# Four picks of 32 tokens in one gather transfer, mixed by 128x32 blocks in four column positions

## What was changed

A batch is now four picks, and the tiles come one after the other. Transfer number a of a batch brings four picks of the 32 tokens 32a to 32a+31: partition 32k+t holds pick k of token t. So the picks and the gates of a group, which VectorE finds with a token on each partition, are turned by 16 small matmuls into PSUM and copied from there. The token rows are written four times over the partitions, in eight steps of 16 matmuls for each tile, where eight transposes stood. The mixing block is 128x32 (a 0/1 pattern scaled for each partition), and its product goes to 32 partitions of the sum, one of four column positions of TensorE. The number of transfers, their bytes and the number of mixing matmuls are as before. Slots are released by batch, four at a time.

```diff
     for j in range(3 * KH + LATE):
-        JOBS_AT.setdefault(4 + 7 * j // 4, []).append(...)
+        JOBS_AT.setdefault(2 + 7 * j // 8, []).append(...)
...
-    PICKS, BATCH, GROUPS = H * K, 2, 2 * NT * PEER_H // 2
+    PICKS, GROUPS = H * K, NT * PEER_H
...
         def tile_of(g):
-            return 2 * (g // (2 * H)) + g % 2
+            return g // H
...
                     if n >= RING:
-                        pool.wait_ge(spent, n - RING + 1)
+                        pool.wait_ge(spent, (n - RING) // BATCH + 1)
...
+                def turn(g, scored, parts=(0, 1)):
...
+                    for a in range(FAN):
+                        for kk in range(FAN):
+                            o = ps[PART * kk:PART * kk + PART, 5, 0:2 * K].rearrange("p (s c a) -> p s c a", s=2, a=FAN)
+                            src = own_pick[:, g % 2].rearrange("p s (c k) -> p s c k", k=FAN)
+                            last = nc.tensor.matmul(o[:, n0:n1, :, a], ident[:, PART * a:PART * a + PART], src[:, n0:n1, :, kk],
+                                                    start=True, stop=True)
+                    last.then_inc(turned, len(parts))
...
+                def rows(i, step):
+                    banks = ROW_BANKS[i]
...
+                    if step >= len(banks):
+                        pe.wait_ge(r_out, 8 * i + step - len(banks) + 1)
+                    a, c = step // 2, step % 2
+                    bank = banks[step % len(banks)]
+                    for k in range(4 * c, 4 * c + 4):
+                        src = hn[:, k, i * P + PART * a:i * P + PART * (a + 1)]
+                        for kk in range(FAN):
+                            last = nc.tensor.matmul(ps[PART * kk:PART * (kk + 1), bank, (k % 4) * P:(k % 4 + 1) * P], src, ident[:],
+                                                    start=True, stop=True)
+                    last.then_inc(r_ps, 1)
...
+                def mixing(b):
+                    i, j = place(b)
+                    pe.wait_ge(diagonal, BATCH * (b + 1))
+                    for c in range(2):
+                        for a in range(FAN):
+                            slot = (b * BATCH + a) % RING
+                            last = nc.tensor.matmul(ps[PART * a:PART * a + PART, BANK[i] + c], block_of[:, b % BLOCKS, a],
+                                                    ring[:, slot, D + 512 * c:D + 512 * (c + 1)],
+                                                    start=False, stop=j + BATCH == PICKS, skip_group_check=True)
+                    last.then_inc(spent, 1)
...
-                scores(0)
+                scores(0, 0)
                 pe.wait_ge(scaled, 1)
-                rows(0, 0)
-                rows(1, 2)
+                for step in range(6):
+                    rows(0, step)
                 query(2)
+                turn(0, 1, (0,))
+                turn(0, 1, (1,))
                 query(3)
-                pe.wait_ge(r_out, 4)
+                for step in range(6, 8):
+                    rows(0, step)
+                pe.wait_ge(r_out, 8)
                 residual(0)
                 residual(1)
-                scores(1)
+                scores(1, 1)
                 query(4)
                 query(5)
-                scores(2)
+                turn(1, 2)
+                scores(2, 2)
+                scored = 3
                 for b in range(BATCHES):
-                    i, j = place(b)
+                    if b % PER == 3 and b // PER + 2 < GROUPS:
+                        turn(b // PER + 2, scored)
+                    i = b // TILE
+                    if b % TILE == TILE - 1 and i + 1 < NT:
+                        for step in range(3):
+                            rows(i + 1, step)
+                    if b % TILE == 0 and i >= 1:
+                        for step in range(3, 8):
+                            rows(i, step)
...
+                def rows_out(i, step):
+                    a, c = step // 2, step % 2
+                    if i >= 1:
+                        act.wait_ge(dotted, PICKS * i - FAN + a + 1)
+                    act.wait_ge(r_ps, 8 * i + step + 1)
+                    bank = ROW_BANKS[i][step % len(ROW_BANKS[i])]
+                    act.activation(hr[:, a, 512 * c:512 * (c + 1)], ps[:, bank], ACT.Copy).then_inc(r_out, 1)
...
-                        act.activation(diag[:, b % DIAGS, x], ident[:], ACT.Copy, scale=mix[:, b % DIAGS, x:x + 1]).then_inc(diagonal, 1)
+                        act.activation(block_of[:, b % BLOCKS, x], spread[:], ACT.Copy, scale=mix[:, b % BLOCKS, x:x + 1]).then_inc(diagonal, 1)
...
+                def picks_taken(g):
+                    i, h = tile_of(g), head_of(g)
+                    dve.wait_ge(turned, 2 * g + 1 if g == 0 else 2 * g + 2)
+                    dve.tensor_copy(pick[:, i, h * K:(h + 1) * K], ps[:, 5, 0:K]).then_inc(picked, 1)
...
                     for x in range(BATCH):
                         n = b * BATCH + x
...
+                        if b % TILE == 0:
+                            dve.wait_ge(r_out, 8 * i + 2 * x + 2)
                         dve.wait_ge(landed[n % RING], 16 * (n // RING + 1))
-                        dve.tensor_tensor_reduce(ring[:, n % RING, 0:D], ring[:, n % RING, 0:D], hr[:, i], 1.0, 0.0, ALU.mult, ALU.add,
+                        dve.tensor_tensor_reduce(ring[:, n % RING, 0:D], ring[:, n % RING, 0:D], hr[:, x], 1.0, 0.0, ALU.mult, ALU.add,
...
                 for b in range(BATCHES):
                     g, at = b // PER, b % PER
                     products(b)
...
-                        if at == 1:
+                        if at == 0:
                             keys_found(g + 2)
-                        elif at == 3:
+                        elif at == 1:
                             experts_found(g + 2)
-                        elif at == 5:
+                        elif at == 2:
                             picks_found(g + 2)
+                        else:
+                            picks_taken(g + 2)
+                            gates_taken(g + 2)
```

More of the change, by code:

```diff
@@ L1937 @@
 JOBS_AT = {}
+FAN, PART = 4, 32
+BATCH = FAN
+BATCHES = NT * PEER_H * TOPK // BATCH
+PER = TOPK // BATCH
 def _jobs():
[L1942 to L1945, removed]
+    for r in range(3, PEER_H):
+        JOBS_AT.setdefault(PER * (r - 3), []).append(("query", 2 * r))
+        JOBS_AT.setdefault(PER * (r - 3) + 1, []).append(("query", 2 * r + 1))
+        JOBS_AT.setdefault(PER * (r - 3) + 2, []).append(("scores", r))
     for j in range(3 * KH + LATE):
-        JOBS_AT.setdefault(4 + 7 * j // 4, []).append(("conv", j) if j < 3 * KH else ("late", j - 3 * KH))
-    JOBS_AT.setdefault(82, []).append(("late_sum", 0))
+        JOBS_AT.setdefault(2 + 7 * j // 8, []).append(("conv", j) if j < 3 * KH else ("late", j - 3 * KH))
+    JOBS_AT.setdefault(41, []).append(("late_sum", 0))
     for h in range(PEER_H):
[L1950 to L1954, removed]
+        JOBS_AT.setdefault(46 + PER * h, []).append(("query", QUERIES + 2 * h))
+        JOBS_AT.setdefault(47 + PER * h, []).append(("query", QUERIES + 2 * h + 1))
+        JOBS_AT.setdefault(48 + PER * h, []).append(("scores", PEER_H + h))
+    JOBS_AT.setdefault(52, []).append(("residual", 2))
+    JOBS_AT.setdefault(76, []).append(("residual", 3))
 _jobs()
@@ L1978, in peer @@
     LOW = -3.0e38
-    PICKS, BATCH, GROUPS = H * K, 2, 2 * NT * PEER_H // 2
-    BATCHES, PER = NT * PICKS // BATCH, K // BATCH
-    DIAGS = 4
+    PICKS, GROUPS = H * K, NT * PEER_H
+    TILE = PICKS // BATCH
+    BLOCKS = 4
     with core.stage("peer") as st:
@@ L1996, in peer @@
         found = st.sb("found", [P, 2, K])
-        which = st.sb("which", [P, K])
         ex, sums = st.sb("ex", [P, 2, K]), st.sb("sums", [P, GROUPS, 2])
+        own_pick = st.sb("own_pick", [P, 2, 2, K])
         pick = st.sb("pick", [P, NT, PICKS], U32)
         gate, dots = st.sb("gate", [P, NT, PICKS]), st.sb("dots", [P, NT, PICKS])
-        acts, mix = st.sb("acts", [P, DIAGS, BATCH]), st.sb("mix", [P, DIAGS, BATCH])
-        diag = st.sb("diag", [P, DIAGS, BATCH, P])
+        acts, mix = st.sb("acts", [P, BLOCKS, BATCH]), st.sb("mix", [P, BLOCKS, BATCH])
+        block_of = st.sb("block", [P, BLOCKS, BATCH, PART])
+        spread = st.sb("spread", [P, PART])
         stat = st.sb("stat", [P, NT, 4])
@@ L2015, in peer @@
         scaled = st.sem("scaled")
-        BANK = (0, 2, 6, 0)
+        BANK = (0, 2, 0, 2)
+        ROW_BANKS = ((0, 1, 2, 3, 6, 7), (4,), (6, 7), (6, 7))
         (loaded, own, q_out, s_ps, s_out, r_ps, r_out, picked, e_in, e_out, dotted, gelued, mixed, diagonal, spent,
@@ L2022, in peer @@
             "lroot", "hn"))
+        which_ready, gate_ready, turned, taken = (st.sem(n) for n in ("which", "gatev", "turned", "taken"))
         landed = [st.sem(f"row{n}") for n in range(RING)]
@@ L2037, in place, with turns_before @@
             return tile_of(g), head_of(g) * K + b % PER * BATCH
+        SCORED = [("scores", r) for r in range(3)]
```

(140 more changed lines are left out.)

50 lines of the change are left out of this document (26 added, 24 removed).

## What the kernel has to compute

```python
def peer_ffn(h, w_query, keys1, keys2, expert_u, expert_v):
    q = (hf @ w_query).reshape(t, PEER_HEADS, 2, PEER_HALF)
    s1 = jnp.einsum('thc,hnc->thn', q[:, :, 0], keys1)
    s2 = jnp.einsum('thc,hnc->thn', q[:, :, 1], keys2)
    v1, i1 = lax.top_k(s1, PEER_TOPK)
    v2, i2 = lax.top_k(s2, PEER_TOPK)
    cand_s = (v1[..., :, None] + v2[..., None, :]).reshape(t, PEER_HEADS, PEER_TOPK * PEER_TOPK)
    cand_i = (i1[..., :, None] * PEER_NKEYS + i2[..., None, :]).reshape(t, PEER_HEADS, PEER_TOPK * PEER_TOPK)
    top_s, top_pos = lax.top_k(cand_s, PEER_TOPK)
    idx = jnp.take_along_axis(cand_i, top_pos, axis=-1)
    gate = jax.nn.softmax(top_s, axis=-1)
    ...
        act = jax.nn.gelu(jnp.einsum('thkd,td->thk', expert_u[ib], hb), approximate=False)
        return jnp.einsum('thk,thkd->td', gb * act, expert_v[ib])
```

## Where the time went without the edit

| what | value |
|---|---|
| median time | 3085.31 us |
| span of the profiled execution | 3093.1 us |
| PE, DVE, ACT, POOL busy | 2680.1, 1340.9, 593.3, 696.4 us |
| moved | 1049.69 MB, mean 339 GB/s |
| GB/s in slices 5 to 16 of 40 (expert layer of the first block) | 275 426 425 427 426 426 427 426 427 426 426 425 |
| GB/s in slices 22 to 40 (from 1624 us on) | 133 381 425 421 423 416 418 400 426 427 423 426 427 427 421 423 411 424 341 |
| chain that ended last, by line | matmul of L2223 17%, gather into the ring 14%, others up to 2% each |

### Profiler output for the unedited kernel

One profiled execution on the slowest core, in us unless ns is written; L12 is line 12 of the kernel. 1 busy time (PEld: TensorE's weight loads), 2 busy tenths in 40 slices (PEclk: granted clock), 3 DMA queues, 4 the chain that ended last, 5 costly groups with the idle time before them and its releaser, 6 DMA issues. The chain is left out here.

```text
span 3093.1 us, 27689 instructions
## 1 busy us (share of the span) xinstructions
PE 2680.1 (87%) x10052; PEld 1418.2 (46%) x10052; DVE 1340.9 (43%) x3157; ACT 593.3 (19%) x1364; POOL 696.4 (23%) x622
## 2 busy tenths in 40 slices
PE   8999697877888788689999899999988888888777
PEld 6755333332333333244878566666443433343332
DVE  2162300000000000064533776666767767777775
ACT  2132100000000000021120222232222322222222
POOL 0000010000000000001410344333434444444442
PEclk9999799999999999989999999999999999999999
DMA  4103699999999999731323999999999999999998
GB/s 148 35 14 119 275 426 425 427 426 426 427 426 427 426 426 425 304 151 41 110 94 133 381 425 421 423 416 418 400 426 427 423 426 427 427 421 423 411 424 341
DMA packets 139143, 1049.69 MB, mean 339 GB/s; under 512 B 22064, under 2 KB 23168, under 8 KB 48512
## 3 DMA queue, kind: packets, MB, share of 16 engines
q0 software_dynamic: 82944, 545.32, 42.3%
q1 hardware_dynamic: 56064, 502.60, 39.2%
HBM read 1052.03 MB, written 20.97 MB: 347 GB/s over the span
## 5 line engine op out<-in xcount | busy, mean ns | idle before, releaser
L2223 PE MATMUL psum<-peer_ring,peer_diag 128*128 128x512 f32 x2048 | 955.5, 618 | 161.6 <-ACT peer_diag L2287 161.5
L2425 DVE CUSTOM_DVE_ANT_0 peer_ring<-peer_ring,sb_rows 128x1024 f32<-128x1024 f32 x512 | 625.4, 1225 | 365.7 <-DMA peer_ring<-in_peer_uv,peer_pick 356.6
L2073 POOL DMA_INDIRECT peer_ring<-in_peer_uv,peer_pick x512 | 567.0, 1107 | 908.9 <-PE psum L2223 767.5
L2223 PEld LDWEIGHTS psum<-peer_ring,peer_diag 128*128 128x128 f32 x2048 | 393.8, 197 | 675.6 <-issue 423.9
L1131 PE MATMUL psum<-ffn1w_w,sb_y 128*64 128x512 f32 x1872 | 487.0, 627 | 98.6 <-DMA ffn1w_w<-in_w_up 51.9
L1176 DVE TENSOR_TENSOR sb_y<-psum,sb_y 128x512 f32<-128x512 f32 x32 | 22.1, 692 | 862.1 <-ACT sb_y L1159 862.1
L1131 PEld LDWEIGHTS psum<-ffn1w_w,sb_y 128*64 128x64 f32 x1872 | 170.8, 144 | 349.2 <-issue 347.5
L2287 ACT ACTIVATE peer_diag<-sb_ident,peer_mix 128x128 f32<-128x128 f32 x510 | 176.6, 393 | 653.0 <-DVE peer_mix L2459 625.8
L1152 PE MATMUL psum<-ffn1w_w,moe_hT 128*64 128x512 f32 x864 | 226.4, 594 | 35.8 <-DVE moe_hT L1181 33.5
L1228 POOL DMA_INDIRECT expert_rows<-sb_tiles,ffn_block_tok x32 | 32.2, 1006 | 878.5 <-ACT sb_tiles L1165 878.5
L1542 PE MATMUL psum<-sb_y,sb_tiles 128*128 128x256 f32 (+1 forms) x640 | 187.0, 451 | 4.7 <-PEq L105 4.5
(11 more groups left out here) (440 smaller groups left out, 2468.3 us busy)
## 6 DMA issues: line engine op xcount, KB each, us to landing
ffn1w_w<-in_w_gate SPq DMA_DIRECT2D x64, 2048.0 KB, 33.1
ffn1w_w<-in_w_down SPq DMA_DIRECT2D x54, 2048.0 KB, 35.5
ffn1w_w<-in_w_up SPq DMA_DIRECT2D x53, 2048.0 KB, 33.1
sb_tiles<-in_w_in2b SPq DMA_DIRECT2D x56, 512.0 KB, 4.3
sb_rows<-in_w_up SPq DMA_DIRECT2D x11, 2048.0 KB, 35.7
sb_rows<-in_w_down SPq DMA_DIRECT2D x10, 2048.0 KB, 31.6
sb_tiles<-in_w_query SPq DMA_DIRECT2D x30, 512.0 KB, 7.7
sb_tiles<-in_w_out SPq DMA_DIRECT2D x24, 512.0 KB, 3.3
```

Source lines behind the costliest of these rows:

```text
L2073: pool.indirect_dma_start(out=ring[:, slot], out_offset=None, in_=A["peer_uv"], in_offset=bass.IndirectOffsetOnAxis(ap=pick[:, i, j:j + 1] ...
L2223: last = nc.tensor.matmul(ps[:, BANK[i] + c], diag[:, b % DIAGS, x], ring[:, slot, D + 512 * c:D + 512 * (c + 1)], start=False, stop=end, ...
L2425: dve.tensor_tensor_reduce(ring[:, n % RING, 0:D], ring[:, n % RING, 0:D], hr[:, i], 1.0, 0.0, ALU.mult, ALU.add, dots[:, i, j + x:j + x + ...
```

## Measured

The kernel now needs 2.0% more time.

The changed kernel takes 3151.47 us (median of 4 runs, 3143.97 to 3156.72) beside 3087.24 us for the kernel before (median of 4 runs). The ratio is 1.0199, with a 95% interval of 1.0184 to 1.0213. That is some 62 us (the two profiled executions differ by 61.8 us), twice what was forecast.

A forecast was written before the change was run, and what follows sets the result against it. Gather transfers were taken as the bound, with TensorE also near its limit. 10 + 12 + 24 + 5 - 15 = +36 us, rounded down to +30, gave 3115 us, range 3072 to 3165.

The forecast's parts named there:

- the gather transfers bound this part: Between 1860 and 3080 us: gather transfers at 420 GB/s against a 427 floor, so about 20 us at most to win.
- about 270 us: Mixing matmuls on TensorE: four column positions bring 0.13 us a record instead of 0.47, mostly off the path.
- The 15 us forecast for it: Gain counted for TensorE's faster mixing: 15 of the 20 us that the transfers could still win.
- 22 us at the start: Stage start: first gather about 10 us later behind row steps, query product and turn; then about 12 us idle.
- 24 us at the tile boundaries: Three tile boundaries: five row steps and evictions mid-batch, 15 to 25 us against about 10 covered; 8 us each.
- the forecast of 30 us: Net slowdown of the whole kernel: terms summed to +36 us, rounded down to +30 since some stalls overlap.
- A row step: Row step of 32 records on TensorE, six before the first gather: 2 to 3.5 us each with narrower blocks.
- 5 us because releases in fours leave fewer transfers in flight: Ring slots released in fours: fewer transfers in flight, 5 us added.
- The rival of a slower TensorE clock: Theory set up for the experiments: TensorE, less busy, is granted half its speed and slower mixing causes the loss; no chance given.
- An expectation that this would cost under 10 us: Kernel before, freed in fours: 3090 to 3098 us if late release and not its size is the cause.

## Review

### Why the prediction was wrong

The main cause of the 62 us is that ring slots come back four at a time and late, so that too few transfers are in flight. The changed kernel computes gate times gelu for a batch of four only behind the next batch's first product; in the trace, one batch was ready at 2651.1 us and its slots were free for a new gather at 2660.75. With gate times gelu moved right behind the batch's own products, and the tiles finished ahead of the next products, the kernel took 3090.6 us, a ratio of 0.9997 (0.9988 to 1.0007) to the kernel before. The second of the two moves alone left it at 1.0171, so the first is worth some 54 us. The time from issue to landing, between 2600 and 3000 us, hints at how many transfers are under way: a median of 14.4 us before, 10.0 us after and 12.3 us with the early gate times gelu; at 2.46 us a transfer that is, by estimate, about 6, 4 and 5 of ten slots.

- Forecast: the gather transfers bound this part and TensorE's gain would hardly show. Right. TensorE's mixing went from 955.5 to 410.9 us busy. The forecast had about 270 us for it, which the full clock would have given (0.12 us a record, 0.13 forecast); the granted clock fell, and the forecast hadn't counted on that. With gate times gelu early, the kernel was as fast as before and not faster. The 15 us forecast for it were of the right order: behind the start the transfers idle 3 us up to the first tile boundary (2112 us), where the kernel before, with TensorE busy throughout, idles 10 us up to 2200, and 5 us less at the end.
- Forecast: 22 us at the start and 24 us at the tile boundaries. Too much. The transfers idle 9 us more at the start and 13.5 us at the three boundaries. These two terms, 23 us too large, hid that much of the miss: without them the forecast of 30 us would have been 7. A row step was put at 2 to 3.5 us; on the trace it takes 0.9 to 1.1 us at full clock, since its 128x32 matmuls run side by side too.
- Forecast: 5 us because releases in fours leave fewer transfers in flight. This is the step that failed. The mechanism was named, but its size was a guess, and how late a batch is released between the stalls wasn't counted; moving gate times gelu alone was worth some 54 us. The loss shows as a trickle of short gaps, 33 us more than before in the quiet part (away from the start, the boundaries, the finishes and the end), and the longer stalls find too little in the ring to cover them. One ring slot more took the changed kernel to a ratio of 1.0033, some 51 us: between 2200 and 3060 us the transfers idle 18 us in that run instead of 64.
- Not foreseen: the finish of a tile (its mean, reciprocal and output rows). ScalarE waits for the tile's mean before it builds the mixing blocks, and VectorE computes that mean behind four products instead of two; the transfers idle 6.2, 6.9 and 4.6 us at the three finishes. Moving the finish forward took these stalls out of the trace and some 9 us off the time (1.0171, 1.0146 to 1.0196), which isn't clear of noise, so what the finishes cost is known only roughly.
- The rival of a slower TensorE clock fell as the main cause. With idle matmuls added to keep the granted clock at 0.85 instead of 0.60, the ratio was still 1.0163, 11 us less, and the transfers stayed at 395 GB/s.
- As far as these runs show, it takes both lateness and size of the release. Freeing in fours with an early gate times gelu left no net loss (0.9997). The kernel before, whose pairs also wait for the next pair's first product but whose slots are freed one by one, lost some 80 us (1.0254) when they were freed in fours and nothing else was changed. An expectation that this would cost under 10 us failed. Of the 54 us, the wait for the next batch's first product makes about 44 and VectorE's search work about 10: with gate times gelu behind the search and ahead of that product the ratio was 1.0029.

What stays open: with the early gate times gelu the trace has 5 us more idle transfers than before between 2200 and 3060 us and 11 us less from 1760 to 2200 us and at the end, so level is in part a matter of gains and losses that cancel; they weren't tried apart. Nor was the changed kernel with slots freed one by one.

### What to carry to other kernels

When a ring of buffers feeds a stage that is bound by transfers, count the time from the last step that makes a batch ready to the issue of the next transfer into its buffers, and the number of buffers freed together. A larger batch made both larger here, and the matmul time it saved was worth some 12 us of less idle transfers. If the batch has to grow, do the step that frees it directly behind its own work, ahead of anything that waits for the next batch, or add a slot; each took back most of the loss here.

### What the runs showed of the hardware

Taking work from TensorE lowered its clock. The mean granted clock between 2600 and 3000 us fell from 0.96 to 0.60, and stretches stand at 0.50, where 16 mixing records take 3.64 us; at full clock, around 2103 us, they take 1.92 us. In those 400 us TensorE was busy for 326 us before and 146 after. The Trainium skill, page "TensorE: Matmul & The Clock Gate", section "What's actually happening", calls the half rate (1.2 GHz) the state of an engine that isn't kept busy and 2.4 GHz that of a busy one; the trace agrees: the mean in that stretch rose from 0.60 to 0.85 when idle matmuls were added.

A shorter time from issue to landing was a bad sign here: 14.4 us at 421 GB/s before, 10.0 us at 395 GB/s after. The kernel before, with nothing but its slots freed in fours, shows the same, 10.0 us at 394 GB/s, so we read it as fewer transfers under way. It doesn't give the rate by itself: with an eleventh slot the changed kernel has 10.8 us at 418 GB/s.
